# A three-block decoder kernel on one core: the order of mask and weighing in the mLSTM, the outputs of an expert turn and the last stores by halves, the relative rows later

**Profiler page.** How to read it: one execution, slowest core, us unless ns; L and a number is a source line. 1 busy time by engine, 2 the same in 40 slices (tenths; PEclk the granted TensorE clock), 3 DMA queues, 4 the chain that set the end, 5 groups by cost and what they waited for, 6 DMA issues and landing times.

```text
span 2214.8 us, 29293 instructions
## 1 busy us (share of the span) xinstructions
PE 1990.0 (90%) x10761; PEld 1429.0 (65%) x10762; DVE 674.5 (30%) x1112; ACT 585.2 (26%) x984; POOL 675.6 (31%) x382
## 2 busy tenths in 40 slices
PE   8997899999999999999999999997895898777774
PEld 6874688888888878888888776765684332222221
DVE  2348641111034235101003666543537010000002
ACT  2126423333212222333222223654421000000000
POOL 4422134444434452444443433331241011011100
PEclk9997999999999999999999999999897899999998
DMA  7411023233223342323223332220156899999996
GB/s 210 113 52 54 20 86 95 95 96 102 92 71 105 99 129 85 96 95 95 95 95 95 100 95 67 67 77 1 57 197 254 341 423 426 426 426 426 424 420 244
DMA packets 155408, 362.55 MB, mean 164 GB/s; under 512 B 16671, under 2 KB 88863, under 8 KB 130752
## 3 DMA queue, kind: packets, MB, share of 16 engines
q1 hardware_dynamic: 142880, 341.35, 41.7%
q10 hardware_dynamic: 7664, 11.71, 2.0%
q0 software_dynamic: 4784, 8.40, 1.0%
HBM read 355.64 MB, written 14.68 MB: 167 GB/s over the span
## 4 chain that ended last, share of the span: by engine, by line
PE 70%; DMA 16%; DVE 11%; issue 2%; ACT 1%; POOL 0%; SPq 0%; POOLq 0%; DVEq 0%; ACTq 0%
PE ps L1772 20%; PE ps L1774 20%; PE ps L1773 20%; DMA wpair<-l_expert 13%; PE ps L2296 5%; DMA xg<-x2d,nowi 2%; PE ps L2194 1%; DVE hres L1170 1%; DVE nmax L1250 1%; PE ps L2175 1%; DVE attn L1260 1%; DVE ratio L1257 1%; DVE hres L1165 1%; PE ps L2121 1%; PE ps L2132 0%
## 5 line engine op out<-in xcount | busy, mean ns | idle before, releaser
L1016 POOL TENSOR_TENSOR wlo<-wraw,whi 128x1024 fp32r<-128x1024 f32 (+2 forms) x244 | 570.8, 2344 | 928.7 <-ACT whi L651 928.1
L1772 PE MATMUL ps<-xhi,whi 128*128 128x512 f32 (+2 forms) x1196 | 461.6, 386 | 1.7 <-DVE v L1398 1.6
L1774 PE MATMUL ps<-xhi,wlo 128*128 128x512 f32 (+2 forms) x1196 | 459.0, 384 | 0.0
L1773 PE MATMUL ps<-xlo,whi 128*128 128x512 f32 (+2 forms) x1196 | 458.7, 383 | 0.0
L651 ACT CAST whi<-wraw 128x1024 fp32r<-128x1024 f32 (+2 forms) x244 | 245.9, 1014 | 608.7 <-PE ps L1774 571.2
L2296 PE MATMUL ps<-wpair,mx 128*32 128x512 f32 (+1 forms) x1920 | 223.2, 611 | 70.6 <-DMA wpair<-l_expert 69.4
L1772 PEld LDWEIGHTS ps<-xhi,whi 128*128 128x128 f32 x1196 | 225.2, 188 | 46.9 <-issue 2.4
L1774 PEld LDWEIGHTS ps<-xhi,wlo 128*128 128x128 f32 x1196 | 225.1, 188 | 43.5
L1773 PEld LDWEIGHTS ps<-xlo,whi 128*128 128x128 f32 x1196 | 225.2, 188 | 42.6
L2296 PEld LDWEIGHTS ps<-wpair,mx 128*32 128x32 f32 x1920 | 68.0, 112 | 224.5 <-issue 224.4
L1324 DVE TENSOR_TENSOR scr<-scr,ps 128x1024 f32<-128x1024 f32 x22 | 26.9, 1221 | 400.0 <-ACT scr L803 400.0
(11 more groups left out here) (383 smaller groups left out, 2362.3 us busy)
## 6 DMA issues: line engine op xcount, KB each, us to landing
wpair<-l_expert SPq DMA_DIRECT2D x180, 1024.0 KB, 26.0
wraw<-ffn_w_gate SPq DMA_DIRECT2D x88, 256.0 KB, 2.8
wraw<-ffn_w_up SPq DMA_DIRECT2D x88, 256.0 KB, 3.0
wraw<-ffn_w_down SPq DMA_DIRECT2D x44, 512.0 KB, 3.4
wraw<-w_in SPq DMA_DIRECT2D x36, 512.0 KB, 3.6
wraw<-attn_w_qkv SPq DMA_DIRECT2D x24, 512.0 KB, 8.7
wraw<-conv_w_in SPq DMA_DIRECT2D x96, 128.0 KB, 2.2
epair<-l_expert SPq DMA_DIRECT2D x12, 1024.0 KB, 16.9
```

Source lines behind the costliest of these rows:

```text
L1016: pool.tensor_tensor(l, wraw[:, s, :, 0:cols], h.bitcast(F32), ALU.subtract).then_inc(w_lo, 1)
L1772: pe.matmul(dst, ahi, bhi, start=start, stop=False)
L1773: pe.matmul(dst, ahi, blo, start=False, stop=False)
L1774: return pe.matmul(dst, alo, bhi, start=False, stop=stop)
```

**Timings so far.**

| what | value |
|---|---|
| median of 3 runs | 2218.88 us (2214.19 to 2219.89) |
| profiled execution: its own time, its span | 2216.64 us, 2214.8 us |
| TensorE busy (matmul, weight load) | 1990.0 us (90%), 1429.0 us (65%) |
| VectorE, ScalarE, GpSimd busy | 674.5 us (30%), 585.2 us (26%), 675.6 us (31%) |
| chain that ended last | PE 70%, DMA 16%, DVE 11%, issue 2%, ACT 1% |
| DMA over the span | 362.55 MB, mean 164 GB/s |
| mLSTM, 1514 to 1582 us | PE busy 11.88 of 16, 11.80 of 16, 12.84 of 17, 15.11 of 19 us |

**Reference program.**

```python
def windowed_gqa(q, k, v, q_gain, k_gain, rel_table, sink):
    ...
    rel = ks[None, :] - qi[:, None]
    bias = jnp.transpose(rel_table[t5_bucket(rel)].astype(jnp.float32), (2, 0, 1))
    ...
    scores = jnp.where(valid, scores + bias, NEG_INF_2)
    ...

def mlstm_scan(q, k, v, ig, lf):          # once forward, once on flipped tokens
    ...
        dlog = jnp.where(tril, b[..., :, None] - b[..., None, :] + igc[..., None, :], -jnp.inf)
        g_inter = b + m[..., None]
        m_row = jnp.maximum(g_inter, jnp.max(dlog, axis=-1))
        w = jnp.exp(dlog - m_row[..., None])
        s = jnp.einsum('bhtd,bhsd->bhts', qc, kc) * w
        ...
        h = num / jnp.maximum(jnp.abs(den), jnp.exp(-m_row))[..., None]
    ...

def hier_moe(h, w_rg, b_rg, w_re, b_re, w_gate, w_up, w_down):
    ...
    def expert_block(args):
        xb, e = args
        return (jax.nn.silu(xb @ w_gate[e]) * (xb @ w_up[e])) @ w_down[e]

    ys = lax.map(expert_block, (xs, blk_e)).reshape(P, D)
    y = jnp.zeros((T, D), ys.dtype).at[row_tok].add(ys * row_w[:, None].astype(ys.dtype))
    return y.reshape(B, S, D).astype(h.dtype)

def second_block(x, ...):
    ...
        x = x + u @ w_out[l]
        x = x + hier_moe(rmsnorm(x, norm2_g[l]), ...)
    return x
```

**Modification.** In the mLSTM the even steps (first direction of a head) now weigh before the mask of the following step; odd steps keep mask before weigh. In the expert turns VectorE copies the first half of the outputs and ScalarE the second, under a semaphore of its own; GpSimd copies the scatter's row column before it waits for the outputs, and runs the dummy operation after. At the end each tile is combined and stored in two halves of 512 columns. At the start the matmul of the relative rows moves behind the first weight pair of the first group, and that group waits for each tile's low part, not for all four tiles.

```diff
@@ -448,6 +448,7 @@
         ht_ready = sem("ht_ready")
         y_kept = sem("y_kept")
         y_stored = sem("y_stored")
+        y_half = sem("y_half")
         y_in = [sem(f"y_in{n}") for n in range(TILES)]
         out_done = sem("out_done")
 
@@ -560,10 +561,11 @@
                 for t in range(TILES):
                     for k in range(TOP):
                         sp.dma_start(wexp[2 * t + k][:, 0:D], y2d[k * SEQ + t * P:k * SEQ + (t + 1) * P, :]).then_inc(y_in[t], 16)
-                for t in range(TILES):
-                    sp.wait_ge(xn_ready, 40 + t + 1)
-                    sp.dma_start(out[0, t * P:(t + 1) * P, :], hres[:, t, :]).then_inc(out_done, 16)
-                sp.wait_ge(out_done, 16 * TILES)
+                for n in range(2 * TILES):
+                    t, c = n // 2, slice(n % 2 * BANKF, (n % 2 + 1) * BANKF)
+                    sp.wait_ge(xn_ready, 40 + n + 1)
+                    sp.dma_start(out[0, t * P:(t + 1) * P, c], hres[:, t, c]).then_inc(out_done, 16)
+                sp.wait_ge(out_done, 16 * 2 * TILES)
 
             def rows_stream(w, chunks, tail, halves):
 
@@ -994,14 +996,22 @@
                     act.wait_ge(h_ready, n)
                 act.activation(gsil[:, :], ps[:, 0, :], ACT.Silu).then_inc(g_silu, 1)
 
+            def keep_half(n):
+
+                act.wait_ge(m_used, n * SLOTS + SLOTS)
+                act.wait_ge(y_stored, n * 16 + 16)
+                act.copy(ybuf[:, BANKF:D], ps[:, 3, :]).then_inc(y_half, 1)
+
             keep_tokens(0)
             gate(0)
             keep_tokens(1)
+            keep_half(0)
             act.wait_ge(units_ready, 1)
             more = act.value_load(be[0:1, UNITS:UNITS + 1], min_val=EXPERTS // 2 - 1, max_val=PAIRS - 1)
             with act.Fori(0, more) as i:
                 gate(i + 1)
                 keep_tokens(i + 2)
+                keep_half(i + 1)
 
 
         @block.gpsimd
@@ -1083,19 +1093,22 @@
             pool.wait_ge(pool_step, 5)
             pool.wait_ge(y_kept, 1)
             pool.dma_start(y2d[0:P, 0:8], ybuf[:, 0:8]).then_inc(y_stored, 16)
-            pool.wait_ge(routed, 1)
             for n in range(2):
                 pool.wait_ge(x2_stored[n], 32)
             last_token, last_row = pool.to_reg(SEQ - 1), pool.to_reg(TOP * SEQ - 1)
+            pool.wait_ge(routed, 1)
 
             steps = Count(idx_now)
 
-            def column(m, n):
+            def column(m, n, kept=False):
 
 
                 if steps.n or not isinstance(n, int):
                     pool.wait_ge(idx_now, steps.now)
                 pool.tensor_copy(nowi[:, m, 0:1], idx[:, m, bass.ds(n, 1)]).then_inc(idx_now, 1)
+                if kept:
+                    pool.wait_ge(y_kept, n + 2)
+                    pool.wait_ge(y_half, n + 1)
                 pool.wait_ge(idx_now, steps.add())
                 pool.tensor_tensor(mark[:, :], ident[:, 0:1], ident[:, 0:1], ALU.mult).then_inc(idx_now, 1)
                 steps.add()
@@ -1113,8 +1126,8 @@
 
             def scatter(n):
 
-                pool.wait_ge(y_kept, n + 2)
-                column(1, n)
+                pool.wait_ge(y_stored, n * 16 + 16)
+                column(1, n, kept=True)
                 pool.indirect_dma_start(y2d[:, :], bass.IndirectOffsetOnAxis(ap=nowi[:, 1, 0:1], axis=0), ybuf[:, :], None,
                                         bounds_check=last_row, oob_is_err=False).then_inc(y_stored, 16)
 
@@ -1537,9 +1550,11 @@
 
             mask(0)
             for u in range(2 * MH + 1):
+                if u % 2 == 0 and u < 2 * MH:
+                    weigh(u)
                 if u + 1 < 2 * MH:
                     mask(u + 1)
-                if u < 2 * MH:
+                if u % 2:
                     weigh(u)
                 if u >= 1:
                     keep_num(u - 1)
@@ -1741,7 +1756,7 @@
 
                 dve.wait_ge(m_used, n * SLOTS + SLOTS)
                 dve.wait_ge(y_stored, n * 16 + 16)
-                dve.tensor_copy(ybuf[:, :], ps[:, 2:4, :].rearrange("p b n -> p (b n)")).then_inc(y_kept, 1)
+                dve.tensor_copy(ybuf[:, 0:BANKF], ps[:, 2, :]).then_inc(y_kept, 1)
 
             hidden(0)
             keep_hidden(0)
@@ -1753,9 +1768,11 @@
 
             for t in range(TILES):
                 dve.wait_ge(y_in[t], 32)
-                for k in range(TOP):
-                    run(dve.scalar_tensor_tensor(hres[:, t, :], wexp[2 * t + k][:, 0:D],
-                                                 wk[:, k, t:t + 1], hres[:, t, :], ALU.mult, ALU.add), xn if k else step)
+                for half in range(2):
+                    c = slice(half * BANKF, (half + 1) * BANKF)
+                    for k in range(TOP):
+                        run(dve.scalar_tensor_tensor(hres[:, t, c], wexp[2 * t + k][:, c],
+                                                     wk[:, k, t:t + 1], hres[:, t, c], ALU.mult, ALU.add), xn if k else step)
 
 
         @block.tensor
@@ -1804,7 +1821,7 @@
                 pair.add(ahead + 1)
                 return ahead + 1
 
-            def token_group(cols=BANKF, chunks=DC, between=None, held=None):
+            def token_group(cols=BANKF, chunks=DC, between=None, held=None, tile_ready=None):
 
                 par = free.mod(2)
                 done = 0
@@ -1834,6 +1851,8 @@
                         k = 2 * u + c
                         for t in range(TILES):
                             tok = slice(t * P, (t + 1) * P)
+                            if tile_ready and k == 0:
+                                tile_ready(t)
                             mm = three(ps[:, 4 * par + t, 0:cols], xhi[:, k, tok], xlo[:, k, tok],
                                        whi[:, s, c, 0:cols], wlo[:, s, c, 0:cols], k == 0, k == chunks - 1)
                     mm.then_inc(w_used, 1)
@@ -1955,11 +1974,13 @@
             for t in range(TILES):
                 pe.wait_ge(x_in[t], 16)
                 turn(t, hres[:, t, :])
-            pe.wait_ge(rel_in, 32)
-            pe.wait_ge(xt_lo, 6)
-            pe.matmul(ps[0:HEADS, 5, 0:NREL], rows[0:BUCKETS + 1, 0, 0:HEADS], rows[0:BUCKETS + 1, 1, :],
-                      start=True, stop=True).then_inc(rel_full, 1)
-            pe.wait_ge(xt_lo, xlow.add(2 * TILES))
+            xlow.add(2 * TILES)
+
+            def relative_rows():
+                pe.wait_ge(rel_in, 32)
+                pe.matmul(ps[0:HEADS, 5, 0:NREL], rows[0:BUCKETS + 1, 0, 0:HEADS], rows[0:BUCKETS + 1, 1, :],
+                          start=True, stop=True).then_inc(rel_full, 1)
+
             def scores(u):
                 b, h = divmod(u, HEADS)
                 nk = (b + 1) * P
@@ -1991,7 +2012,8 @@
                     pe.wait_ge(rel_kept, 1)
                 if g >= 2:
                     pe.wait_ge(acc_free, g - 1)
-                token_group(between=lambda u: turn_rotated(g - 1) if 1 <= g <= 4 and u == 1 else first_scores(u) if g == 5 else None)
+                token_group(between=lambda u: relative_rows() if g == 0 and u == 0 else turn_rotated(g - 1) if 1 <= g <= 4 and u == 1 else first_scores(u) if g == 5 else None,
+                            tile_ready=(lambda t: pe.wait_ge(xt_lo, 2 * (t + 1))) if g == 0 else None)
                 free.add()
 
             pe.wait_ge(acc_free, 6)
@@ -2326,6 +2348,8 @@
 
                 pe.wait_ge(ht_ready, n + 1)
                 pe.wait_ge(y_kept, n + 1)
+                if not isinstance(n, int) or n > 0:
+                    pe.wait_ge(y_half, n)
                 for duo in range(2):
                     s = 8 + 2 * duo
                     for half in range(2):
```

**Forecast.** In the mLSTM the prediction took TensorE as the engine that the chain of waits follows. Gains of 10.5 (mLSTM), 1.4 (end) and 0.5 us (start), about 12.4 us, gave 2206 us, range 2200 to 2213 us.

**Effect.** New time over old: 0.9954, so close to no change.

The changed kernel takes 2209.55 us (2205.53 to 2213.50) against 2218.88 us for the kernel before: 9.3 us less, a ratio of 0.9954 with a 95% interval of 0.9941 to 0.9967. The two profiled executions differ by 7.1 us in their spans (2214.79 and 2207.70 us).

The account below looks back on a forecast made before the run.

Parts of the forecast that it names:

- The gap goes: mLSTM, even steps: weighing before the mask removes TensorE's idle 2.94 us ahead of numerators, four times, 11.8 us.
- Something comes back: mLSTM, odd steps: weights share one buffer and start only after the mask, taking back 0 to 3 us in all.
- strongest way to a slower kernel: mLSTM: odd step's mask, weights, product, row form an uncovered chain, 5 us per head; about 2227 us, slower 0.03.
- the 10.5 us predicted for this stage: mLSTM: gain kept from the 11.8 us of removed waits after taking off what comes back.
- The end, 1.4 us: Kernel's end: shorter output copy 0.6 us, column copied ahead a few tenths, half-size last store perhaps 0.5 us.
- The opening, 0.5 us: Kernel's start: TensorE's 0.34 us wait for the last low part behind the relative rows goes; counted as 0.5 us.

**Why the prediction was nearly right in its total, and not in its terms.**

**The main cause.** In the mLSTM the weighing of each even step used to stand behind a mask that it did not need, and TensorE stood idle for 2.94 us ahead of the numerators, its products of that step, while VectorE did both. With that order changed alone, the kernel took 2209.78 us against 2218.07 us, a ratio of 0.9956 (0.9940 to 0.9973); with all of the change except that order, it took 0.9998 (0.9983 to 1.0014) of the time before. The order is the measured gain of 9.3 us, as far as these runs can tell; the other parts together lie between 3.8 us less and 3.1 us more, and no gain of theirs is shown. Predicted were 2206 us, 12.9 us below the measured time before, from a sum of 12.4 us; the measured time lies within the range given, 2200 to 2213 us. It does so in part by luck, since two errors in the mLSTM's terms, told below, nearly cancel.

**The gap goes: right.** The prediction took four waits of 2.94 us ahead of the numerators of the even steps, 11.8 us, as removed. In the trace after, TensorE's waits ahead of the even numerators add up to 0.38 us.

**Something comes back, 0 to 3 us: mis-sized.** The prediction took off this much for new waits, as the odd steps' weights start later. It was 6.5 us. TensorE's waits ahead of the strengths rose from 3 x 1.17 us to 1.17 + 1.17 + 3.18 us (2.0 us more), and the wait ahead of the last numerators from 0.83 to 5.34 us (4.5 us more). Two things make them:
- In the last step TensorE has only the numerators of the step before, 2.47 us, and no further row to cover mask, Exp and weighing. With GpSimd's subtractions kept out of the stage, the wait ahead of the last numerators is still 3.29 us: the weights were ready at 1558.31 us, and the weighing began at 1558.73 us, right behind VectorE's work on earlier outputs. So the chain of mask and Exp and VectorE's own list end within 0.4 us of each other. The prediction named a serial chain of this kind (with a product and a row in it) as its strongest way to a slower kernel, feared for all four heads; it is bare in one.
- VectorE's small 128x4 operations, 0.17 us as a rule, took up to 2.21 us while GpSimd subtracted for 2.36 us. With the subtractions moved out of the stage all of them took 0.17 us, and the two waits fell by 1.8 and 2.05 us. The prediction did not look at GpSimd at all. The Trainium skill has this on its page "SBUF — State Buffer", section "Who interferes with whom": a VectorE instruction with two SBUF inputs contends with a GpSimd instruction that reads SBUF, and the pair of ports that they share is an exclusive lock. The trace agrees: the four operations held up have both inputs in SBUF and began behind the subtraction, while the weighing, with one input in PSUM, took its usual 2.07 us beside one. The kernel before had the same clash, with rows of up to 1.06 us, but where TensorE's next work did not wait for them.

**The clock: left out of the sum.** The same 208 TensorE instructions were busy 50.69 us before and 45.79 us after, at a mean granted clock of 0.81 and 0.86; the two levels in the mean are 2.4 and 1.2 GHz. The numerators of steps 2, 4 and 6 took 3.75, 4.67 and 4.67 us before, each after an idle 2.94 us, and 2.47, 2.50 and 2.47 us after. The granted clock in them was 0.64, 0.50 and 0.50 before and 1.00 after. So 4.9 us of the stage's gain of 9.8 us is not idle time removed but rows made faster. The Trainium skill, page "TensorE: Matmul & The Clock Gate", section "HAM oscillation — how this bites in real kernels", tells of a matmul kernel whose every burst starts slow again after its wait. The trace agrees at three of the four even steps only: the numerators of step 0 had waited 2.96 us and took 2.50 us at a clock of 1.00. So that a wait of this length alone lowers the clock is not shown; that the order moves it is. With the order alone changed the stage's clock was 0.86, and with all of the change except the order it was 0.81 again. This gain, which the prediction did not have, nearly made up for the term above, and so the 10.5 us predicted for this stage came out at 9.8 us by luck.

**The end, 1.4 us: mis-sized.** The prediction counted 1.4 us for a shorter copy of the outputs, the row column copied ahead and a smaller last store. From the end of the last expert product to the end of the span it took 25.40 us before and 25.17 us after, 0.2 us less. The copy by two engines and the column copied ahead gave 0.8 us (from that product's end to the issue of the scatter 2.51 us before, 1.68 us after), and the half-size last store 0.6 us (3.05 to 2.43 us behind the last combination). But the prediction held that the combination takes the same by halves, and it does not: a half takes 0.752 us, more than half of 1.285 us, so VectorE needs 12.0 us where it needed 10.3 us, and the combination ends 1.2 us later after the scatter. With the combination and the stores put back to whole tiles the end took 22.9 us from the scatter instead of 23.5 us, in one trace of each.

**The opening, 0.5 us: nothing.** The prediction counted 0.5 us for the wait of the first product behind the relative rows. The first product starts 3.54 us after the first weight cast begins (10.56 us), before it was 4.56 us (cast at 10.03 us): 1.02 us earlier. The relative rows then cost 1.02 us of TensorE's busy time behind the first pair. What had been in the shadow of a wait was moved into the open, and the two cancel: to the first turning matmul behind the first group (48.96 and 49.55 us) it takes 38.9 us from that cast before and 39.0 us after.

**What the two profiles differ in besides.** The Exp that opens the mLSTM came 4.8 us later in the changed kernel's profile. That is not the change: with the same program up to there, the kernels with the order put back, with whole tiles at the end, and with the subtractions moved reached it at 1518.07, 1518.04 and 1514.69 us, against 1520.33 us in the changed kernel and 1515.52 us in the kernel before. Between 260 and 330 us the granted clock was 1.00 in the one before and 0.95 in the changed one. So the difference of the two spans, 7.1 us, is no better measure than the medians' 9.3 us.

**What to carry to other kernels.**

In an in-order engine, look at what stands ahead of the operation that the bottleneck waits for, and whether that operation needs it: here a swap of two calls was worth 8 to 9 us, and three more elaborate edits together nothing that the runs could show. When a wait on TensorE goes, look at the clock of the rows behind it too, and look for what the removed wait had hidden: here VectorE's list became the path, with small rows in it that GpSimd held up, and the last step lay bare. Halving an operation to start a store earlier can cost more than the store gives: here the halves took VectorE 12.0 us against 10.3 us, and the smaller store gave 0.6 us back.

**What the runs showed of the hardware.**

- A VectorE operation of 128x4 elements with both inputs in SBUF took 0.17 us, but up to 2.21 us while a GpSimd subtraction of 2.36 us was running; with the subtractions elsewhere, all sixteen took 0.17 us. A weighing with one input in PSUM took 2.07 us beside such a subtraction, as without it.
- With 4.9 us less idle time in a stage of 67 us, the same TensorE instructions were busy 4.9 us less, at a granted clock of 0.86 instead of 0.81. Behind waits of 2.94 to 2.96 us the same numerators took 2.50, 3.75, 4.67 and 4.67 us.
- A VectorE combination of 128x512 f32 took 0.752 us and one of 128x1024 1.285 us: by these two, an estimate of 0.22 us of each does not depend on its size (2 x 0.752 - 1.285).
